# Modulation-weight and input-weight loads rearranged, one bias row moved between engines, one wait added

## The chip, the cores and the metric

One Trainium2 chip, all 8 cores. Every core runs the same program on its own 256 of the 2048 tokens, with its own copy of all weights, and no core waits for another. The metric is device time in microseconds (us) of the slowest core.

## What is computed

One layer on x (2048 x 1024) with a conditioning vector c (1024), all in float32:

```
mod = silu(c) @ w_ada + b_ada          # 3072 values: shift, scale, gate
h = layer_norm(x) * (1 + scale) + shift
xa, ga, u, v, gb = split(h @ w_in)     # five blocks of 512 columns
ya = pool_mixer(xa, w_pool) * pool_scale * silu(ga)      # causal windows 2, 4, 8, 16
yb = gelu(u) * (w_sgu @ layer_norm(gelu(v)) + b_sgu) * silu(gb)   # chunks of 128 tokens
y = concat(ya, yb) @ w_out
out = layer_norm(2**0.25 * x + gate * y) * ln_g + ln_b
```

## The kernel before, in words

Every core reads about 30 MB of weights once, as float32. Precision is kept by splitting each weight and activation tile into a high part (ScalarE copies to float32r: `high_a`, L417, for the first weights, `high_b`, L427, for the others) and a low part (VectorE subtracts: `low_a`, L571, `low_b`, L576). TensorE then makes three products for each pair of tiles (`product`, L808 to L810).

**Loads.** SyncE issues nearly all loads, one after another from one program, so a load that must wait for its buffer holds back all behind it. There are three streams. The modulation tiles `mods` are 12 loads of 1 MB into three slots (`load_m`): m0 to m7 hold shift and scale columns, m8 to m11 the gate. The first weights `w_a` (columns v, u, gb, ga of `w_in`) are eight tiles a0 to a7 of 1 MB in three slots (`load_a`); a0 and a7 are loaded as two halves of 512 KB, the others by one load each, whose rows are 8 KB. The weights `w_b` are twelve units b0 to b11 of 512 KB in six slots (`load_b`): b0 to b3 are the xa columns of `w_in`, b4 to b11 the rows of `w_out`. The order on SyncE is x, m0, a0, m1, a1, ... m7, a7, b0, b1, a table of small weights (`smalls`), b2, m8, b3, b4, b5, m9, b6, b7, m10, b8, b9, b10, m11, b11. `GATES_AFTER` says after which b units the four gate tiles stand.

**Opening.** VectorE takes the statistics of x for the halo and two token tiles. GpSimd makes the reciprocal deviation (a power, L356) and the offset (L359). ScalarE normalises (L482), TensorE transposes.

**Phase A.** For each of the eight tiles VectorE multiplies the two rows of m_k with silu(c) and sums them (`mods_of`, L600), ScalarE makes h, both split a_k, and TensorE multiplies.

**After phase A** each engine runs a fixed list. ScalarE: `high_b(0)`, gelu of v, `high_b(1)`, gelu of u, silu of gb, `high_b(2)`, the normalisation of v (L457), `high_b(3)`, silu of ga (L516), copies of xa, `high_b(4)` and so on. VectorE: statistics of v, `low_b(0)`, `low_b(1)`, `low_b(2)`, the gate products, one half of gate tile m8, `low_b(3)`, the other half, `y_sgu`, `y_low_of(2)`, `y_low_of(3)`, `low_b(4)`, `low_b(5)`, window sums, further `low_b`, `y_pool`, `y_low_of(0)`, `y_low_of(1)`, and the pieces of the output (`z_piece`, L707 on). TensorE: four xa units, with the product with w_sgu (L915) ahead of the third, then the output units, which need `low_b` and `y_low`, then the output by pieces.

**The gate.** The first 512 gate columns are summed by VectorE (m8, m9), the other 512 by TensorE out of m10 and m11 into four strips of 32 equal rows (`gate_strips`, L958). The bias row `b_gate` enters the first strip by a matmul with ones (L952). ScalarE copies the strips to SBUF (L546), a matmul with ones sums them over the partitions (L971), and a copy divides by 32.

Of the kernel before, what the change touches and what calls it, by code (L numbers as in the profile page):

```python
# [45 lines left out]
A_COUNT = sum(A_PARTS)  # L46
A_HALVES = (0, KT - 1)
COPIED_ACT, COPIED_DVE = (0, 1, 2, 3, 6, 7), (4, 5)
# [11 lines left out]
STRIPS, STRIP = 4, 32  # L60
GATES_AFTER = (2, 5, 7, 10)
SMALLS = 2 * G * P + G * HALO + G
# [22 lines left out]
def hybrid_layer(nc, x, x_halo, mods, w_a, w_b, vectors, rows, smalls, out):  # L85
# [3 lines left out]
    with ExitStack() as ctx:  # L89
# [3 lines left out]
        def sem(name):  # L93
            return ctx.enter_context(nc.semaphore(name))
# [101 lines left out]
        gate_strips_done, gate_parts_ready = sem("gate_strips_in_psum"), sem("gate_strips_copied")  # L196
        b_gate_landed = sem("b_gate_landed")
        gate_rows, gate_ready = sem("gate_rows_in_psum"), sem("gate_rows_ready")
# [43 lines left out]
        def wait_landed_a(eng, k, half):  # L242
            if k in A_HALVES or not half:
                uses = [i for i in range(k % A_LAND, k + 1, A_LAND) if i in A_HALVES or not half]
                eng.wait_ge(a_landed[k % A_LAND][half], len(uses) * 16)

# [39 lines left out]
        def _(sp):  # L286
# [10 lines left out]
            def load_a(k):  # L297
                if k >= A_LAND:
                    wait_split_a(sp, k - A_LAND)
                if k in A_HALVES:  # L300
                    for half in range(2):
                        cut = slice(half * D, (half + 1) * D)
                        sp.dma_start(a_land(k)[:, cut], w_a[k][:, cut]).then_inc(a_landed[k % A_LAND][half], 16)
                else:
                    sp.dma_start(a_land(k), w_a[k]).then_inc(a_landed[k % A_LAND][0], 16)

# [17 lines left out]
            load_b(1)  # L324
            sp.dma_start(small[:, :], smalls).then_inc(small_landed, 16)
            for n in range(2, B_UNITS):
                load_b(n)
                for pair, unit in enumerate(GATES_AFTER):
                    if unit == n:
                        load_m(KT + pair)  # L330
# [234 lines left out]
        def _(dve):  # L565
# [174 lines left out]
            for j in X_ORDER:  # L740
                x_stats_of(j)
            dve.wait_ge(c_row_ready, 2)

            def copy_turned(k):
# [27 lines left out]
            y_sgu()  # L772
            y_low_of(2)
            y_low_of(3)
            low_b(4)
            low_b(5)
# [13 lines left out]
            y_low_of(1)  # L790
            low_b(11)
            dve.wait_ge(ln_landed, 32)
            last_of_tile = [max(n for n, p in enumerate(OUT_PIECES) if p[0] == j) for j in range(TILES)]
# [9 lines left out]
        def _(pe):  # L803
# [142 lines left out]
            def gate_strips(nth):  # L946

                pair = GATE_PAIRS_DVE + nth
                if nth == 0:
                    pe.wait_ge(gb_silu, PAIRS)  # L950
                    pe.wait_ge(b_gate_landed, 16)
                    mm(bank[0:STRIP, STRIPS_BANK, :], ones[0:1, 0:STRIP], gate_bias[:, :], start=True, stop=False,  # L952
                       skip_group_check=True)
                wait_landed_m(pe, KT + pair)
                tile = mF[:, (KT + pair) % M_SLOTS, :, :].rearrange("p s d -> p (s d)")
                for i in range(STRIPS):
                    k = nth * STRIPS + i
                    last = mm(bank[i * STRIP:(i + 1) * STRIP, STRIPS_BANK, :], csilu[:, k:k + 1].broadcast_to([P, STRIP]),  # L958
                              tile[:, half_cols(i)], start=(nth == 0 and i > 0), stop=(nth == 1), skip_group_check=True)
                last.then_inc(gate_strips_done, 1)  # L960

            def gate_as_rows(half):
# [6 lines left out]
                else:  # L969
                    pe.wait_ge(gate_parts_ready, 1)  # L970
                    last = mm(bank[:, GATE_BANKS[1], :], ones[:, :], gate_parts, start=True, stop=True)  # L971
# [78 lines left out]
```

## Time and profile before

| | |
|---|---|
| three runs shown | 129.42, 129.43, 124.04 us, median 129.42 |
| profiled execution | 124.49 us |
| its slowest core, first to last instruction | 122.7 us (core 3); the eight cores 120.1 to 122.7 us |
| busy share of TensorE, VectorE, ScalarE, GpSimd | 83%, 80%, 50%, 21% |
| loads | 30.01 MB read, mean 253 GB/s over the span |
| chain that ended last | TensorE 36%, DMA 31%, VectorE 16%, ScalarE 8% |
| granted TensorE clock, mean of the cores | 0.957 to 0.981 of full speed |

The profile lists each instruction with its start and length in us from the start of the core's span, and in brackets how long its engine had been idle before it and what ended that wait. A load is listed at its issue; the issue view adds how long after it the data had landed. Shares of busy time are means over stages with different limits, so a stage is read from its own stretch.

### The profile page before, as it was taken

What the parts mean: (1) busy time and instruction counts of PE and PEld (TensorE: products, weight loads), DVE (VectorE), ACT (ScalarE), POOL (GpSimd) and SP (SyncE); (2) the same over time, 40 slices, a digit from 0 to 9 for tenths busy, and PEclk for the clock granted to TensorE, in tenths of its full rate; (3) what the DMA queues carried; (4) which work ended last, traced back from release to release, by engine and by line L of the source; (5) the groups of instructions that cost most, each with busy time, mean ns of one, the idle gap of its engine ahead of it and who ended that gap; (6) DMA issues with size and microseconds to landing.
All of it is one profiled execution on the core that took longest, in us unless ns stands there. A gap on an engine that the chain in (4) does not pass through costs nothing.

```text
span 122.7 us, 1756 instructions; the slowest of 8 cores (120.1 to 122.7 us)
## 1 busy us (share of the span) xinstructions
PE 101.6 (83%) x637; PEld 87.2 (71%) x637; DVE 98.1 (80%) x186; ACT 61.9 (50%) x103; POOL 25.5 (21%) x32
## 2 busy tenths in 40 slices
PE   0676569989799999895999999997999999999200
PEld 0516358979598989694989989996888385789100
DVE  0658479786898987878979999999999963659991
ACT  3447593634554635416099999877700272113010
POOL 2034400000000000000002810699600000005970
PEclk9999999999999999999999999999999999999955
DMA  2899999999999999999999999995792630000224
GB/s 39 207 339 323 288 326 323 328 366 320 360 368 342 320 336 355 347 288 272 345 318 305 350 362 335 334 327 222 216 402 100 200 142 5 0 3 0 85 85 171
DMA packets 6574, 31.17 MB, mean 254 GB/s; under 512 B 748, under 2 KB 1044, under 8 KB 4390
## 3 DMA queue, kind: packets, MB, share of 16 engines
q1 hardware_dynamic: 6512, 31.04, 75.6%
q8 instruction: 5, 0.08, 0.3%
q14 instruction: 3, 0.02, 0.1%
q10 hardware_dynamic: 54, 0.02, 0.1%
HBM read 30.01 MB, written 1.05 MB: 253 GB/s over the span
## 4 chain that ended last, share of the span: by engine, by line
PE 36%; DMA 31%; DVE 16%; ACT 8%; issue 3%; POOL 2%; DVEq 1%; SPq 1%; ACTq 0%
DMA w_float<-in_w_a 24%; PE banks L808 10%; PE banks L810 9%; PE banks L809 9%; DMA x<-in_x 6%; ACT w_high L417 5%; DVE w_low L571 4%; DVE x_norm L708 2%; DVE w_ada L600 2%; DVE x_norm L720 2%; DVE gate_b L707 2%; PE banks L958 2%; PE banks L915 1%; PE banks L939 1%; ACT x_norm_turned L431 1%
## 5 line engine op out<-in xcount | busy, mean ns | idle before, releaser
L808 PE MATMUL banks<-h_high,w_high 128*128 128x256 f32 (+1 forms) x128 | 36.8, 287 | 0.0
L809 PE MATMUL banks<-h_low,w_high 128*128 128x256 f32 (+1 forms) x128 | 36.3, 283 | 0.0
L810 PE MATMUL banks<-h_high,w_low 128*128 128x256 f32 (+1 forms) x128 | 36.3, 283 | 0.0
L417 ACT ACTIVATE w_high<-w_float 128x1024 fp32r<-128x1024 f32 (+1 forms) x20 | 17.3, 881 | 19.5 <-DMA w_float<-in_w_a 19.5
L571 DVE TENSOR_TENSOR w_low<-w_float,w_high 128x1024 fp32r<-128x1024 f32 (+1 forms) x20 | 20.0, 1010 | 7.4 <-ACT w_high L417 7.3
L808 PEld LDWEIGHTS banks<-h_high,w_high 128*128 128x128 f32 x128 | 24.4, 191 | 0.8 <-issue 0.2
L809 PEld LDWEIGHTS banks<-h_low,w_high 128*128 128x128 f32 x128 | 24.3, 190 | 0.6 <-issue 0.2
L810 PEld LDWEIGHTS banks<-h_high,w_low 128*128 128x128 f32 x128 | 24.3, 190 | 0.0
L600 DVE SCALAR_TENSOR_TENSOR w_ada<-w_ada,c_row 128x1024 f32<-128x1024 f32 x20 | 23.8, 1218 | 0.0
L576 DVE TENSOR_TENSOR w_low<-w_float,w_high 128x1024 fp32r<-128x1024 f32 x12 | 15.5, 1308 | 1.2 <-ACT w_high L427 1.2
L808 PE MATMUL banks<-w_high,y_high 128*128 128x512 f32 (+1 forms) x40 | 14.7, 367 | 0.7 <-issue 0.7
L375 POOL TENSOR_TENSOR v_rstd<-v_var_eps,minus_half 128x4 f32<-128x4 f32 x2 | 2.9, 1471 | 53.4 <-DVE v_var_eps L631 53.4
L810 PE MATMUL banks<-w_high,y_low 128*128 128x512 f32 (+1 forms) x40 | 14.0, 350 | 0.0
L809 PE MATMUL banks<-w_low,y_high 128*128 128x512 f32 (+1 forms) x40 | 14.0, 349 | 0.0
L427 ACT ACTIVATE w_high<-w_float 128x1024 fp32r<-128x1024 f32 x12 | 12.5, 1060 | 0.7 <-DMA w_float<-in_w_b 0.6
L808 PE MATMUL banks<-w_high,h_high 128*128 128x512 f32 x16 | 7.4, 466 | 4.5 <-DVE h_low L624 3.4
L808 PEld LDWEIGHTS banks<-w_high,y_high 128*128 128x128 f32 x40 | 7.5, 188 | 3.8 <-issue 2.8
L809 PEld LDWEIGHTS banks<-w_low,y_high 128*128 128x128 f32 x40 | 7.5, 188 | 1.2 <-issue 0.2
L810 PEld LDWEIGHTS banks<-w_high,y_low 128*128 128x128 f32 x40 | 7.5, 188 | 1.1
L808 PEld LDWEIGHTS banks<-w_high,h_high 128*128 128x128 f32 x16 | 3.2, 202 | 6.4 <-DVE w_low L571 5.6
L451 ACT ACTIVATE y_high<-x_norm_turned 128x512 fp32r<-128x512 f32 x4 | 2.5, 633 | 9.4 <-DVE x_norm_turned L691 8.2
L437 ACT ACTIVATE h_high<-x_norm_turned,mod_cols 128x272 fp32r<-128x272 f32 x8 | 4.9, 606 | 4.2 <-DVE mod_cols L607 4.1
(112 smaller groups left out, 148.3 us busy)
## 6 DMA issues: line engine op xcount, KB each, us to landing
w_ada<-in_mods SPq DMA_DIRECT2D x11, 1024.0 KB, 14.7
w_float<-in_w_a SPq DMA_DIRECT2D x6, 1024.0 KB, 14.9
w_float<-in_w_b SPq DMA_DIRECT2D x12, 512.0 KB, 10.7
w_float<-in_w_a SPq DMA_DIRECT2D x4, 512.0 KB, 12.8
x<-in_x SPq DMA_DIRECT2D x2, 512.0 KB, 6.9
w_ada<-in_mods SPq DMA_DIRECT2D x2, 512.0 KB, 9.1
w_ada<-in_rows SPq DMA_DIRECT2D x2, 512.0 KB, 4.3
out<-x_norm SPq DMA_DIRECT2D x3, 256.0 KB, 2.0
```

Source lines behind the costliest of these rows:

```text
L375: gp.tensor_tensor(vrs[:, j, :], vve[:, j, :], minus_half[:, :], ALU.pow).then_inc(v_rstd, 1)
L417: nc.scalar.activation(a_split(k)[0][:, cut], a_land(k)[:, cut], ACT.Copy).then_inc(w_high, 1)
L427: nc.scalar.activation(b_split(n)[0], b_land(n), ACT.Copy).then_inc(w_high, 1)
L437: high = nc.scalar.activation(hH[:, k, :], xT[:, k, :], ACT.Identity, bias=shift, scale=scale)
L451: nc.scalar.activation(pair_of(yH, pair), pair_of(y, pair), ACT.Copy).then_inc(y_high, 1)
L571: vec.tensor_tensor(low, a_land(k)[:, part_cols(k, part)], high.bitcast(F32), ALU.subtract).then_inc(w_low, 1)
L576: vec.tensor_tensor(low, b_land(n), high.bitcast(F32), ALU.subtract).then_inc(w_low, 1)
L600: vec.scalar_tensor_tensor(out=block_of, in0=block_of, scalar=1.0, in1=c_row[:, :], op0=ALU.mult, op1=ALU.mult, accum_out=total).then_inc( ...
L707: dve_steps.then(dve, vec.tensor_tensor(tmp, bank[:, out_bank, 0:width], gateB[:, cut], ALU.mult))
L808: mm(to, sh, mh, start=start, stop=False, **check)
L809: mm(to, sh, ml, start=False, stop=False, **check)
L810: return mm(to, sl, mh, start=False, stop=stop, **check)
```

## The change

Four edits, and one exchange of two steps:

1. Each w_a tile comes in two loads of half its columns (4 KB of each 8 KB row). From the fourth tile on, each half waits only for the same half of the tile that had the slot before.
2. The first gate tile m8 is requested right after `smalls`, ahead of b2 (it was behind b2).
3. The matmul that put the b_gate row into the strips goes. VectorE adds 32 times the row to one row of the copied strips, after its last `low_b`, and the summing matmul waits for that.
4. VectorE waits, before the first modulation tile, until GpSimd has made all three x offsets.
5. On VectorE `low_b(4)` moves ahead of `y_low_of(3)`.

```diff
-A_HALVES = (0, KT - 1)
-GATES_AFTER = (2, 5, 7, 10)
+GATES_AFTER = (1, 5, 7, 10)
...
         def wait_landed_a(eng, k, half):
-            if k in A_HALVES or not half:
-                uses = [i for i in range(k % A_LAND, k + 1, A_LAND) if i in A_HALVES or not half]
-                eng.wait_ge(a_landed[k % A_LAND][half], len(uses) * 16)
+            eng.wait_ge(a_landed[k % A_LAND][half], (k // A_LAND + 1) * 16)
...
             def load_a(k):
-                if k >= A_LAND:
-                    wait_split_a(sp, k - A_LAND)
-                if k in A_HALVES:
-                    for half in range(2):
-                        cut = slice(half * D, (half + 1) * D)
-                        sp.dma_start(a_land(k)[:, cut], w_a[k][:, cut]).then_inc(a_landed[k % A_LAND][half], 16)
-                else:
-                    sp.dma_start(a_land(k), w_a[k]).then_inc(a_landed[k % A_LAND][0], 16)
+                for half in range(2):
+                    if k >= A_LAND:
+                        before = k - A_LAND
+                        wait_split_a(sp, before, (half + 1) * A_PARTS[before] // 2 - 1)
+                    cut = slice(half * D, (half + 1) * D)
+                    sp.dma_start(a_land(k)[:, cut], w_a[k][:, cut]).then_inc(a_landed[k % A_LAND][half], 16)
...
             sp.dma_start(small[:, :], smalls).then_inc(small_landed, 16)
+            assert GATES_AFTER[0] == 1
+            load_m(KT)
             for n in range(2, B_UNITS):
...
             dve.wait_ge(c_row_ready, 2)
+            dve.wait_ge(x_offset, NX)
...
             y_low_of(2)
+            low_b(4)
             y_low_of(3)
-            low_b(4)
             low_b(5)
...
             low_b(11)
+            dve.wait_ge(gate_parts_ready, 1)
+            dve.wait_ge(b_gate_landed, 16)
+            vec.scalar_tensor_tensor(out=gate_parts[0:1, :], in0=gate_bias[:, :], scalar=float(STRIP), in1=gate_parts[0:1, :],
+                                     op0=ALU.mult, op1=ALU.add).then_inc(gate_bias_added, 1)
             dve.wait_ge(ln_landed, 32)
...
-                    pe.wait_ge(b_gate_landed, 16)
-                    mm(bank[0:STRIP, STRIPS_BANK, :], ones[0:1, 0:STRIP], gate_bias[:, :], start=True, stop=False,
-                       skip_group_check=True)
...
-                              tile[:, half_cols(i)], start=(nth == 0 and i > 0), stop=(nth == 1), skip_group_check=True)
+                              tile[:, half_cols(i)], start=(nth == 0), stop=(nth == 1), skip_group_check=True)
...
-                    pe.wait_ge(gate_parts_ready, 1)
+                    pe.wait_ge(gate_bias_added, 1)
```

## Rows read from the trace of the kernel before

**Rows 1.** Spans and mean granted clock of two cores.

```profile
core 3: 122.7 us, clock 0.974
...
core 6: 122.6 us, clock 0.981
```

**Rows 2.** Windows, core 3: stretch, length, busy by engine, clock, DMA share, GB/s.

```profile
10.40:15.40 5.00, 3.54 (x20) 3.10 (x21) 3.31 (x9) 2.83 (x5) 2.26 (x2) 1.00 1.04 312
20.00:44.00 24.00, 22.79 (x165) 21.25 (x164) 20.11 (x32) 12.22 (x16) 0.00 (x0) 1.00 0.99 342
53.50:58.30 4.80, 3.40 (x26) 3.08 (x26) 3.50 (x7) 2.51 (x3) 0.00 (x0) 1.00 0.96 270
...
70.00:78.00 8.00, 8.00 (x63) 7.52 (x62) 7.76 (x13) 8.00 (x20) 1.36 (x3) 1.00 1.00 349
```

**Rows 3.** Timeline of ScalarE, core 3: start, length, idle time before it in brackets.

```profile
22.48 1.06 ACT L417 ACTIVATE w_high<-w_float 128x1024 fp32r<-128x1024 f32 x1 [2.90 <-DMA w_float<-in_w_a]
...
54.64 1.06 ACT L417 ACTIVATE w_high<-w_float 128x1024 fp32r<-128x1024 f32 x1 [4.26 <-DMA w_float<-in_w_a]
```

**Rows 4.** Chain of waits, core 6, around 70 us: start, length, what.

```profile
57.24 12.84 DMA w_float<-in_w_b
```

**Rows 5.** Timeline of ScalarE, core 6: the high part of b2, idle time before.

```profile
70.10 1.06 ACT L427 ACTIVATE w_high<-w_float 128x1024 fp32r<-128x1024 f32 x1 [1.20 <-DMA w_float<-in_w_b]
```

**Rows 6.** Timeline of VectorE, core 6: low_b(2), second output piece.

```profile
71.20 1.23 DVE L576 TENSOR_TENSOR w_low<-w_float,w_high 128x1024 fp32r<-128x1024 f32 x1 [1.50 <-ACT w_high L427]
...
108.45 0.69 DVE L707 TENSOR_TENSOR gate_b<-banks,c_row 128x512 f32<-128x512 f32 x1 [1.45 <-PE banks L810]
```

**Rows 7.** Timeline of ScalarE, core 3: the high part of b2.

```profile
70.09 1.06 ACT L427 ACTIVATE w_high<-w_float 128x1024 fp32r<-128x1024 f32 x1
```

**Rows 8.** Timeline of VectorE, core 3: low_b(2), y_low_of(1), second output piece.

```profile
71.17 1.23 DVE L576 TENSOR_TENSOR w_low<-w_float,w_high 128x1024 fp32r<-128x1024 f32 x1 [0.19 <-ACT w_high L427]
...
100.66 0.68 DVE L697 TENSOR_TENSOR y_low<-x_norm_turned,y_high 128x512 fp32r<-128x512 f32 x1
...
108.58 0.69 DVE L707 TENSOR_TENSOR gate_b<-banks,c_row 128x512 f32<-128x512 f32 x1 [1.45 <-PE banks L810]
```

**Rows 9.** Timeline of SyncE, core 3: issue of b2 and m8.

```profile
58.54 0.33 SPq L312 DMA_DIRECT2D w_float<-in_w_b  x1
...
58.91 0.43 SPq L295 DMA_DIRECT2D w_ada<-in_mods  x1
```

**Rows 10.** Issues of b2 and m8, core 3: KB, us to landing.

```profile
w_float<-in_w_b SPq DMA_DIRECT2D x1, 512.0 KB, 9.6
...
w_ada<-in_mods SPq DMA_DIRECT2D x1, 1024.0 KB, 12.0
```

**Rows 11.** Timeline of SyncE, core 6: issue of m8.

```profile
57.62 0.67 SPq L295 DMA_DIRECT2D w_ada<-in_mods  x1
```

**Rows 12.** Issue of m8, core 6: KB, us to landing.

```profile
w_ada<-in_mods SPq DMA_DIRECT2D x1, 1024.0 KB, 14.9
```

**Rows 13.** Timeline of TensorE, core 3, after the xa units.

```profile
85.11 0.47 PE L808 MATMUL banks<-w_high,y_high 128*128 128x512 f32 x1 [0.72 <-issue]
...
95.43 1.04 PE L952 MATMUL banks<-b_gate_row,ones 1*32 1x512 f32 x2
...
101.71 0.40 PE L808 MATMUL banks<-w_high,y_high 128*128 128x512 f32 x1
...
106.13 1.02 PE L971 MATMUL banks<-u_gelu,ones 128*128 128x512 f32 x2
```

**Rows 14.** Timeline of ScalarE, core 3: copy of the strips.

```profile
104.07 0.60 ACT L546 ACTIVATE u_gelu<-banks 128x512 f32<-128x512 f32 x1 [0.43 <-PE banks L958]
```

**Rows 15.** Timeline of the opening, core 3: GpSimd and ScalarE.

```profile
9.01 0.56 POOL L356 TENSOR_TENSOR x_rstd<-x_var_eps,minus_half 128x1 f32<-128x1 f32 x1 [1.74 <-DVE x_var_eps L591]
...
11.39 1.48 POOL L356 TENSOR_TENSOR x_rstd<-x_var_eps,minus_half 128x1 f32<-128x1 f32 x1 [1.46 <-DVE x_var_eps L591]
...
13.78 1.52 ACT L482 ACTIVATE x_norm<-x,x_offset,x_rstd 128x512 f32<-128x512 f32 x2 [2.17 <-POOL x_offset L359]
```

More of the change, by code:

```diff
@@ L196, in hybrid_layer @@
         gate_strips_done, gate_parts_ready = sem("gate_strips_in_psum"), sem("gate_strips_copied")
-        b_gate_landed = sem("b_gate_landed")
+        b_gate_landed, gate_bias_added = sem("b_gate_landed"), sem("gate_bias_added")
         gate_rows, gate_ready = sem("gate_rows_in_psum"), sem("gate_rows_ready")
```

## The prediction

> **What bounds the kernel now.** I read the spans first: core 3 is the slowest with 122.7 us and core 6 is 0.1 behind [rows 1], so both have to be followed. Then the windows. From 20 to 44 us the DMA share is 0.99 at 342 GB/s [rows 2]: the queue is never empty there, and phase A runs at the pace of the loads. ScalarE shows it as well: it stood idle for 2.90 us before the second w_a tile and for 4.26 before the seventh [rows 3].
>
> Next I looked for the point where the loads hand the pace to the engines. That point is b2. On core 6 the chain of waits itself runs through its load: issued at 57.24, landed 12.84 later at 70.08 [rows 4]. ScalarE waited 1.20 us for it before the high part of b2 at 70.10, and VectorE 1.50 before the low part at 71.20 [rows 5, 6]. On core 3 ScalarE came to the same step at 70.09 and did not wait [rows 7].
>
> What comes after is rigid. From the low part of b2 to the second output piece it is 108.58 - 71.17 = 37.41 us on core 3, which did not wait for the load, and 108.45 - 71.20 = 37.25 on core 6, which did [rows 6, 8]. So b2 acts as a starting gun: the end lies 52.6 us behind the high part of b2 on core 3 and 52.5 on core 6 [rows 1, 5, 7].
>
> **The change, part by part.**
>
> *The gate tile ahead of b2.* Loads land in the order of their issue. On core 3 b2 was issued at 58.54 and landed after 9.6, at 68.1; m8 at 58.91 and landed after 12.0, at 70.9 [rows 9, 10]. The two change places behind the same `smalls`, and the queue is full, so the last of the pair lands when the last one did: b2 at about 70.9 on core 3, where ScalarE wants it at 70.09, and on core 6 at 57.62 + 14.9 = 72.5, where it already started at 70.10 because of this load [rows 5, 7, 10, 11, 12]. The high part of b2 starts 0.8 later on core 3 and 2.4 later on core 6. Behind it on ScalarE are queued the normalisation of v, `high_b(3)` and the silu of ga, on which the w_sgu product waits; behind the low part on VectorE is everything to the end. SyncE passes m8's wait at once, since it is for the sums of m5, which VectorE makes two tiles earlier. Issued sooner, m8 fills no hole, as there is none. The first use of m8 comes after `low_b(2)`, so nobody gains from having it sooner.
>
> *TensorE's savings.* The bias matmul takes 1.04 us and the idle time before the first output unit is 0.72, which `low_b(4)` ahead of `y_low_of(3)` removes [rows 13]. Together that is 1.8 us of TensorE's path, but VectorE's list is as long as before, and `y_low_of(1)` ends at 100.66 + 0.68 = 101.34, while the product that needs it starts at 101.71 [rows 8, 13]. TensorE can come forward by 0.37 and then waits for VectorE, which is what is late next. I take -0.3, bounds -0.4 and 0.
>
> *The added step on VectorE.* No row has one partition; the nearest is a product 512 columns wide, 0.69 us [rows 8]. Bounds 0.1 and 0.7; I take 0.7. ScalarE has the strips at 104.07 + 0.60 = 104.67 [rows 14], so the add ends at about 105.4, and TensorE's summing matmul starts at 106.13 [rows 13]: covered with 0.7 to spare. What is queued behind it is the first output piece; VectorE was idle for 1.45 before the second one [rows 8], which takes in the delay. Price 0. With the cover gone it would be 0.7.
>
> *The wait in the opening.* GpSimd's power took 0.56 us alone and 1.48 beside VectorE's modulation product; ScalarE was idle for 2.17 until the last offset [rows 15]. With the wait the power at 11.39 may take 0.56 as well, which brings the last offset forward by 0.9 at least; queued behind the waiting VectorE are the modulation sums of tile 0, which ran beside it and now start about as much later. But the second w_a tile lands at 22.4 by the loads alone, and TensorE runs dry before it [rows 3]. Gain or loss is gone there: price 0, bounds -0.2 and +0.2.
>
> *The w_a tiles in halves.* Six more loads on SyncE, issued while it waits anyway: 0. The first half reaches ScalarE about 1.5 us sooner (half of 1.05 MB at 342 GB/s). At a6 on core 3, where ScalarE was idle for 4.26, that could bring TensorE's last tile forward by about 1 us [rows 3]; but a later b2 is waited for all the same, so it is worth 0.
>
> The cost is the rate. Half a tile is rows of 4 KB out of 8 KB. The trace has two stretches of it: a0 in the opening, where 10.4 to 15.4 us ran at 312 GB/s, and a7, where 53.5 to 58.3 us ran at 270, against 342 with whole tiles [rows 2]. The bytes moved would have taken 5.0 x 312 / 342 = 4.56 and 4.8 x 270 / 342 = 3.79 us, so a split tile lost 0.44 and 1.01 us. The b units, as large but with their rows end to end, ran beside the gate tiles at 349 from 70 to 78 us [rows 2] and lost nothing. Six more split tiles therefore cost between 0 and 6.1 us on the queue, all of it ahead of b2. The two stretches where w_a itself moves in halves disagree by a factor of two, a7 is the nearer of them (mid-stream, behind a whole mods tile), and the b units pull the other way: I take 0.5 a tile, 3.0 in all.
>
> The Trainium skill, "DMA: Bandwidth & Descriptors", section "Rules for kernel authors", asks for at least 1 MiB per DMA for full bandwidth, which speaks against this edit. The b units at 349 GB/s do not bear it out as a rule on size alone, the stretch of a7 does; by the rule the sum has 6.1 for this term, by the b units 0.
>
> **The sum.** Core 3: +0.8 + 3.0 - 0.3 = +3.5. Core 6: +2.4 + 3.0 - 0.3 = +5.1. The profiled execution took 124.49 us, 1.8 more than its span, so 128.0 from core 3 and 129.6 from core 6. That core 6 lags at b2 may not come back on the same core, and I take 128.5. The sum stands against 124.49, near the lowest run shown (124.04); the median shown is 129.42, 4.9 above it.
>
> **The rivals.**
>
> *Halves at full rate (only the gate tile counts).* For it: the b units' 349 GB/s. Against: the 270 of a7. Core 3 ends at +0.5, core 6 at +2.1: 125.0 to 126.6.
>
> *Every half pays as a7 did.* For it: a7 is the same form of load in mid-stream, and each a tile would stand behind a whole mods tile as a7 does. Against: a0 lost less than half as much. Core 3 +0.8 + 6.1 - 0.3 = +6.6, core 6 +8.2: 131.1 to 132.7. The rule of 1 MiB per DMA in the Trainium skill, "DMA: Bandwidth & Descriptors", "Rules for kernel authors", would have it so.
>
> *Not slower: b2 still lands in time.* If the stream came forward by 0.8 us on core 3 and 2.4 on core 6, b2 would not be waited for. Then the earlier a6 (up to 1.0) and the 0.3 count: 124.49 - 1.3 = 123.2. It decides at b2's landing against 70.1 us. Against it: a DMA share of 0.99, so there is no idle time in the stream to win.
>
> *The wait on the offsets does not do what it says.* GpSimd may be no faster with VectorE idle; the opening stays as it is, and the total changes by nothing, since the loads cover it.
>
> **How the numbers follow.** Chances: forecast (0.2 to 0.8 us a tile) 0.40, halves at full rate 0.34, every half as a7 0.16, not slower 0.10. The fourth rival changes no total. The range leaves out most of "not slower" and the upper half of "as a7": 124.8 to 131.9. The forecast's own range is 126.2 (core 3, 0.2 a tile) to 131.4 (core 6, 0.8). About 2%, here 2.5 us, is what a measurement of this kernel tells from no change. Over 127.0 lie most of the forecast (0.34), all of "as a7" (0.16) and a late core of the full-rate case (0.05): slower 0.55. The full-rate case and most of "not slower" lie within: 0.41. Faster would need an end below 122.0, for which no row has a price: 0.04.
>
> **What would show it.** The landing of b2 behind that of m8, and idle time of ScalarE before the high part of b2 on all cores; 37 us again from `low_b(2)` to the second output piece; a wait of TensorE for `y_low_of(1)`; GB/s between 20 and 44 us near 342 (full rate), 316 (forecast) or 294 (as a7; a pair of tiles, 2.1 MB, takes 6.1 us at 342 GB/s and then 0.5 or 1.0 more). The prediction is wrong if the stream keeps 342 GB/s, or if b2 lands before ScalarE comes to it.

## The result

The change made the kernel slower. In the first comparison the changed kernel took 131.56 us in the median (four executions, 130.52 to 131.98) and the kernel before 127.17 (124.04 to 129.43): ratio 1.057, interval 1.037 to 1.078. The ratio does not set the two medians against each other: it goes by two executions of the changed kernel, 131.28 and 131.98, and the two shorter ones of the kernel before, 124.04 and 124.92. In all four executions of the changed kernel two to six cores showed a granted TensorE clock of 0.82 to 0.88. The clocks of the four executions of the kernel before are not on record, but wherever they are, executions of 125.0 us and less had all cores above 0.9, and those of 129.5 and more had cores under 0.9. Run again later, the changed kernel had executions with all cores above 0.93 as well: four of 127.62 to 128.92 us, ratio 1.034, interval 1.029 to 1.038. The forecast of 128.5 us was 1.032 of the execution it was summed against.

So there are two things to explain: what costs 3.4% at the same clock, and where the rest came from. Spans of the first profiled execution (131.28 us) by core, with the mean granted clock:

```profile
core 2: 129.6 us, clock 0.821
...
core 4: 127.8 us, clock 0.824
...
core 6: 125.0 us, clock 0.963
core 7: 127.4 us, clock 0.964
```

In the profiled execution of the kernel before, all cores stood between 0.957 and 0.981. The page of the slowest core shows the clock in 40 slices of 3.2 us, in tenths, and then the shares of the chain that ended last:

```profile
PEclk9999998887588888888888888888888888888865
...
PE 52%; DMA 28%; DVE 11%; SPq 3%; issue 1%; ACT 1%; DVEq 1%
```

The clock falls in the seventh slice (about 20 us, in phase A, while TensorE is working) and stays low to the end. TensorE holds 52% of the chain, where it held 36% before. The windows of the same core (stretch, length, busy by engine, clock, DMA share, GB/s) give the level:

```profile
20.00:44.00 24.00, 20.46 (x126) 18.98 (x125) 16.96 (x27) 9.27 (x12) 0.00 (x0) 0.77 0.97 304
...
80.00:100.00 20.00, 20.00 (x119) 18.57 (x118) 19.79 (x30) 10.62 (x22) 9.69 (x8) 0.81 0.62 228
```

0.81 is neither of TensorE's two levels: 0.81 of 2.4 GHz is 1.94, between 1.2 and 2.4. From 80 to 100 us TensorE has no free moment. On core 7 of the same execution, at full clock in that stretch, it has 1.54 us of them:

```profile
80.00:100.00 20.00, 18.46 (x117) 16.57 (x117) 19.79 (x30) 10.95 (x23) 9.70 (x8) 1.00 0.65 229
```

The loads of core 2 run at 304 GB/s from 20 to 44 us, against 342 on core 3 before [rows 2].

Timelines of core 2 (start, length, idle time before in brackets), ScalarE at the high part of b2:

```profile
74.58 1.06 ACT L424 ACTIVATE w_high<-w_float 128x1024 fp32r<-128x1024 f32 x1 [1.13 <-DMA w_float<-in_w_b]
```

VectorE at `low_b(2)`, at the added step, and at the second output piece:

```profile
75.67 1.22 DVE L573 TENSOR_TENSOR w_low<-w_float,w_high 128x1024 fp32r<-128x1024 f32 x1 [1.82 <-ACT w_high L424]
...
110.76 0.68 DVE L792 SCALAR_TENSOR_TENSOR u_gelu<-b_gate_row,u_gelu 1x512 f32<-1x512 f32 x1 [3.77 <-ACT u_gelu L543]
...
115.30 0.69 DVE L704 TENSOR_TENSOR gate_b<-banks,c_row 128x512 f32<-128x512 f32 x1 [1.81 <-PE banks L812]
```

VectorE on core 7 of the same execution, whose clock was 0.964, at the same two steps:

```profile
76.09 1.23 DVE L573 TENSOR_TENSOR w_low<-w_float,w_high 128x1024 fp32r<-128x1024 f32 x1 [2.52 <-ACT w_high L424]
...
113.16 0.69 DVE L704 TENSOR_TENSOR gate_b<-banks,c_row 128x512 f32<-128x512 f32 x1 [1.14 <-PE banks L812]
```

From `low_b(2)` to the second piece it is 39.63 us on core 2 and 37.07 on core 7, in one execution, beside 37.41 and 37.25 before [rows 6, 8]. All six cores at 0.82 to 0.84 took 39.6 to 40.3 for it, the two at 0.96 took 37.07.

The same views of the changed kernel at full granted clock, from the later profiled execution (127.62 us, slowest core 1). Its page:

```profile
span 125.9 us, 1764 instructions; the slowest of 8 cores (123.9 to 125.9 us)
...
PEclk9999999999999999999999999999999999999955
...
DMA 49%; DVE 29%; ACT 6%; PE 6%; issue 4%; SPq 2%; DVEq 1%; ACTq 0%
```

ScalarE, core 1, at the high part of b2:

```profile
73.50 1.06 ACT L424 ACTIVATE w_high<-w_float 128x1024 fp32r<-128x1024 f32 x1 [1.48 <-DMA w_float<-in_w_b]
...
100.42 0.63 ACT L448 ACTIVATE y_high<-x_norm_turned 128x512 fp32r<-128x512 f32 x1 [9.01 <-DVE x_norm_turned L688]
```

VectorE, core 1, at `low_b(2)`, `low_b(10)`, `y_low_of(1)`, the added step and the second output piece:

```profile
74.59 1.22 DVE L573 TENSOR_TENSOR w_low<-w_float,w_high 128x1024 fp32r<-128x1024 f32 x1 [1.75 <-ACT w_high L424]
...
102.81 1.22 DVE L573 TENSOR_TENSOR w_low<-w_float,w_high 128x1024 fp32r<-128x1024 f32 x1 [1.04 <-ACT w_high L424]
103.95 0.68 DVE L694 TENSOR_TENSOR y_low<-x_norm_turned,y_high 128x512 fp32r<-128x512 f32 x1
...
107.79 0.68 DVE L792 SCALAR_TENSOR_TENSOR u_gelu<-b_gate_row,u_gelu 1x512 f32<-1x512 f32 x1 [2.01 <-ACT u_gelu L543]
...
111.67 0.69 DVE L704 TENSOR_TENSOR gate_b<-banks,c_row 128x512 f32<-128x512 f32 x1 [1.14 <-PE banks L812]
```

With the slowest core before [rows 1, 7, 8] the ends come apart as follows (us, differences of the rows' starts):

| stretch | before, core 3 | forecast, core 3 | changed, core 2, clock 0.82 | changed, core 1, clock 0.975 |
|---|---|---|---|---|
| high part of b2 starts | 70.09 | +3.8 | +4.5 | +3.4 |
| `low_b(2)` to second output piece | 37.41 | -0.3 | +2.2 | -0.3 |
| second piece to the end | 14.1 | 0 | +0.2 | +0.1 |
| span | 122.7 | 126.2 | 129.6 | 125.9 |

At full clock the two terms of the sum are there in their sizes, and DMA is 49% of the chain. At 0.82 the middle stretch, forecast 0.3 shorter, is 2.2 longer. Core 1 is no exception: on all eight cores of that later execution ScalarE waited for b2, 0.78 to 1.80 us, and the middle stretch was 37.06 to 37.09 us.

Where the loads lose it is seen at full clock too. SyncE, core 1:

```profile
55.89 0.45 SPq L292 DMA_DIRECT2D w_ada<-in_mods  x1
60.38 0.96 SPq L307 DMA_DIRECT2D w_float<-in_w_b  x2
```

Issues of that core between 53 and 57 us (KB, us to landing), with m8:

```profile
w_ada<-in_mods SPq DMA_DIRECT2D x1, 1024.0 KB, 16.1
```

Its chain of waits (start, length, what):

```profile
17.41 18.23 DMA w_float<-in_w_a
...
38.02 18.44 DMA w_float<-in_w_a
...
59.22 1.15 DVE w_low L568
60.38 13.10 DMA w_float<-in_w_b
```

m8 is issued at 55.89 and lands at 72.0, b2 at 60.38 and lands at 73.5: b2 is behind m8, as forecast. b2 is issued as soon as VectorE has split the last part of the w_a tile whose slot it takes (59.22 + 1.15). The delay of the w_a tiles thus reaches b2 by its issue (60.38 against 58.54 [rows 9]), and m8 ahead of it in the queue by its flight (13.1 against 9.6 [rows 10]).

### The profile page after: what moved, and what is told of

The parts are those of the page before. It is cut to its first block, busy times and chain, and to the rows that moved or that the text cites. A ratio compares the mean times of both kernels' runs of the same rounds, so it can differ in the third digit from the quotient of the medians.

```text
span 129.6 us, 1764 instructions; the slowest of 8 cores (125.0 to 129.6 us)
## 1 busy us (share of the span) xinstructions
PE 110.1 (85%) x635; PEld 97.0 (75%) x635; DVE 99.3 (77%) x187; ACT 62.5 (48%) x103; POOL 23.9 (18%) x32
## 2 busy tenths in 40 slices
DMA packets 7438, 31.17 MB, mean 241 GB/s; under 512 B 844, under 2 KB 1140, under 8 KB 6022
## 4 chain that ended last, share of the span: by engine, by line
PE 52%; DMA 28%; DVE 11%; SPq 3%; issue 1%; ACT 1%; DVEq 1%
DMA w_float<-in_w_a 17%; PE banks L810 15%; PE banks L811 15%; PE banks L812 15%; DMA w_ada<-in_mods 11%; DVE x_norm L705 2%; DVE w_ada L597 2%; PE banks L957 2%; DVE w_low L568 2%; PE banks L917 2%; DVE x_norm L717 2%; DVE gate_b L704 2%; PE banks L941 2%; SPq L300 1%; SPq L311 1%
## 5 line engine op out<-in xcount | busy, mean ns | idle before, releaser
L810 PE MATMUL banks<-h_high,w_high 128*128 128x256 f32 (+1 forms) x128 | 39.6, 309 | 0.0
L811 PE MATMUL banks<-h_low,w_high 128*128 128x256 f32 (+1 forms) x128 | 39.0, 304 | 0.0
L812 PE MATMUL banks<-h_high,w_low 128*128 128x256 f32 (+1 forms) x128 | 38.9, 304 | 0.0
L810 PEld LDWEIGHTS banks<-h_high,w_high 128*128 128x128 f32 x128 | 27.9, 218 | 0.7 <-issue 0.3
L811 PEld LDWEIGHTS banks<-h_low,w_high 128*128 128x128 f32 x128 | 27.9, 218 | 0.7 <-issue 0.3
L812 PEld LDWEIGHTS banks<-h_high,w_low 128*128 128x128 f32 x128 | 27.9, 218 | 0.0
L810 PE MATMUL banks<-w_high,y_high 128*128 128x512 f32 (+1 forms) x40 | 16.0, 399 | 0.0
L811 PE MATMUL banks<-w_low,y_high 128*128 128x512 f32 (+1 forms) x40 | 15.3, 382 | 0.0
L812 PE MATMUL banks<-w_high,y_low 128*128 128x512 f32 (+1 forms) x40 | 15.3, 382 | 0.0
L372 POOL TENSOR_TENSOR v_rstd<-v_var_eps,minus_half 128x4 f32<-128x4 f32 x2 | 2.9, 1471 | 58.3 <-DVE v_var_eps L628 58.3
L811 PE MATMUL banks<-w_low,h_high 128*128 128x512 f32 x16 | 7.3, 453 | 0.0
```

The source lines that it names most:

```text
L372: gp.tensor_tensor(vrs[:, j, :], vve[:, j, :], minus_half[:, :], ALU.pow).then_inc(v_rstd, 1)
L810: mm(to, sh, mh, start=start, stop=False, **check)
L811: mm(to, sh, ml, start=False, stop=False, **check)
L812: return mm(to, sl, mh, start=False, stop=stop, **check)
```

## The experiments

Ratios are to the kernel before, on the same chip and in the same series; "full" means that every core's mean granted clock was above 0.9. The kernel before had a full median of 123.9 to 124.2 us in all series. A price in us is the ratio's excess over 1, times 124, unless medians are named. "Low executions" are those with at least one core under 0.9.

### The two large parts, alone and together

`halves`: edit 1 alone.

```diff
-                if k in A_HALVES:
...
-                else:
-                    sp.dma_start(a_land(k), w_a[k]).then_inc(a_landed[k % A_LAND][0], 16)
+                for half in range(2):
...
+                    cut = slice(half * D, (half + 1) * D)
+                    sp.dma_start(a_land(k)[:, cut], w_a[k][:, cut]).then_inc(a_landed[k % A_LAND][half], 16)
```

> Before, with all w_a tiles in two loads, and nothing else of the change. Theory (each split tile loses 0.4 to 0.5 us on a full queue): the last mods tile m7 lands 2.5 to 3.5 us later than before (mean of the cores 55.7), the stretch 20 to 44 us runs at about 320 GB/s, the high part of b2 starts about 2 us later, time 126 to 127.5 at full clock. Rival (halves cost nothing, the gate tile does it all): 342 GB/s, 124 to 125. Rival (every half pays as a7 did, 1.0): m7 6 us later, 130. Rival on the clock (the split is what brings the low granted clock): cores at 0.82 to 0.84 in every run; if not, they show the clocks of the kernel before.

Measured: ratio 1.031 (1.025 to 1.036), full median 127.4 us. Windows, core 1:

```profile
10.00:20.00 10.00, 8.37 (x35) 7.36 (x36) 7.51 (x18) 7.79 (x16) 1.05 (x3) 1.00 1.00 324
20.00:44.00 24.00, 20.36 (x149) 19.04 (x147) 18.31 (x29) 10.18 (x14) 0.00 (x0) 1.00 0.99 304
```

ScalarE, core 1, at the high part of b2:

```profile
72.95 1.06 ACT L422 ACTIVATE w_high<-w_float 128x1024 fp32r<-128x1024 f32 x1
```

The DMA engines are as busy as before (0.99) and move 304 GB/s instead of 342; over the eight cores it is 304 to 337, mean 320, against 341 to 346, mean 343. The last modulation tile m7 lands at 59.5 us in the mean of the cores instead of 55.7, later by 3.8, where 2.5 to 3.5 was expected. ScalarE does not wait for b2 here, on none of the eight cores; on core 1, the slowest, it comes to it 2.9 us later than on the slowest before (72.95 against 70.09) because phase A itself ends later. The halves alone cost 3.8 us by the ratio (3.1 to 4.5), 3.5 by the medians, and without a wait for b2.

`gate`: edit 2 alone.

```diff
-GATES_AFTER = (2, 5, 7, 10)
+GATES_AFTER = (1, 5, 7, 10)
...
             sp.dma_start(small[:, :], smalls).then_inc(small_landed, 16)
+            load_m(KT)
```

> Before, with the first gate tile requested ahead of b2, and nothing else of the change. Theory: b2 lands where m8 landed before (mean of the cores 70.5 instead of 67.4), ScalarE waits for it on nearly all cores, the high part of b2 starts 1 to 2.4 us later, and from the low part of b2 to the second output piece it stays 37.4: 125 to 126.6. Rival (it fills a hole in the queue or is hidden): 124 to 124.9.

Measured: ratio 1.020 (1.016 to 1.025), full median 126.7 us. ScalarE on core 3 of its profiled execution (that core's clock 0.971):

```profile
68.73 1.06 ACT L429 ACTIVATE w_high<-w_float 128x1024 fp32r<-128x1024 f32 x1 [1.23 <-DMA w_float<-in_w_b]
```

This core waits for b2 now, which it did not before [rows 7]; that the step still starts 1.4 us earlier than in those rows is because phase A ended sooner on this core in this execution. The price is 2.5 us by the ratio (1.9 to 3.1), at or above the upper end of the forecast's 0.8 to 2.4. The kept trace shows only part of it. It is of an execution of 130.56 us in which cores 0, 1, 6 and 7 stood at 0.82 to 0.83; three of its four cores at full clock wait for b2, 0.84 to 1.23 us.

VectorE on core 1 of that execution, whose clock was 0.825, at `low_b(2)` and at the second output piece:

```profile
72.36 1.23 DVE L578 TENSOR_TENSOR w_low<-w_float,w_high 128x1024 fp32r<-128x1024 f32 x1 [0.58 <-ACT w_high L429]
...
114.21 0.69 DVE L709 TENSOR_TENSOR gate_b<-banks,c_row 128x512 f32<-128x512 f32 x1 [2.00 <-PE banks L812]
```

That is 41.85 us, on the four low cores 41.55 to 41.86, and 37.25 to 37.40 on the other four. From b2 on this kernel differs from the one before only in where m8 stands, so the low clock lengthens the stretch by some 4 us without any other edit of the change.

`halves_gate`: edits 1 and 2 together, nothing else.

> Before, with the w_a tiles in strided halves and the gate tile ahead of b2, and none of the three small edits. Theory on the time: 128.4 to 129 where all cores have 0.95 or more of the clock, that is the changed kernel without its 0.3. On the clock, theory that the small edits bring the low level (0.82 to 0.84): cores at it in about a quarter of the executions, as with the kernel before (8 of 34 so far); theory that the two load edits bring it: in most executions, as with the changed kernel (9 of 10 so far).

Measured: ratio 1.039 (1.033 to 1.045), full median 129.1 us. 4.8 us, and not 3.8 + 2.5 by the single ratios: with the halves ScalarE is late on its own account, which covers part of the wait for m8. In its profiled execution, all cores at 0.959 to 0.983, ScalarE waits for b2 on every core, 0.98 to 1.90 us, and from `low_b(2)` to the second output piece it is 37.23 to 37.27.

### Why halves are slower

`halves_contig`: the halves, stored end to end, so that each load of 512 KB reads one block.

```diff
-                        sp.dma_start(a_land(k)[:, cut], w_a[k][:, cut])
+                        sp.dma_start(a_land(k)[:, cut], w_a[k][half])
...
-        "w_a": np.concatenate([v, u, gb, ga], axis=2),
+        "w_a": np.concatenate([v, u, gb, ga], axis=2).reshape(KT, P, 2, D).transpose(0, 2, 1, 3),
```

> As the run with all w_a tiles in two loads, but each half lies end to end in memory (rows of 4 KB next to each other instead of 4 KB out of 8). Theory that the layout costs (a row read in two visits): as the kernel before, 342 GB/s from 20 to 44 us, 124 to 125. Theory that the size of a load or of its rows costs: as the strided halves, about 320 GB/s and 126 to 127.5.

Measured: ratio 0.998 (0.995 to 1.001), full median 123.5 us. Windows, core 1:

```profile
20.00:44.00 24.00, 21.07 (x150) 19.34 (x150) 20.09 (x31) 12.28 (x16) 0.00 (x0) 1.00 0.99 338
```

As many loads, of the same size, in the same number of packets (7438 on both pages), and the whole cost is gone: 335 to 341 GB/s on the eight cores, and m7 lands at 56.1 in their mean. The size of a load is not what costs; it is where its rows lie.

`halves_pad`: halves of 4 KB rows again, but the rows of w_a 8448 bytes apart instead of 8192.

```diff
-        "w_a": np.concatenate([v, u, gb, ga], axis=2),
+        "w_a": np.concatenate([v, u, gb, ga, np.zeros((KT, P, 64), np.float32)], axis=2),
```

> All w_a tiles in two strided halves as in the first run, but with 64 unused columns of zeros at the end of each w_a row in memory, so that rows lie 8448 bytes apart instead of 8192. Theory that the distance of 8192 bytes is what costs: as the kernel before, 342 GB/s from 20 to 44 us. Theory that any gap between the 4 KB pieces costs: as the strided halves, 3% over the kernel before.

Measured: ratio 1.018 (1.010 to 1.027), full median 126.3 us. Windows, core 1:

```profile
10.00:20.00 10.00, 8.01 (x47) 7.29 (x48) 7.76 (x18) 7.78 (x16) 1.47 (x2) 1.00 0.99 298
20.00:44.00 24.00, 21.34 (x148) 19.80 (x146) 18.76 (x30) 11.20 (x16) 0.00 (x0) 0.93 0.99 331
```

In mid-stream most of the rate is back (331, against 304 and 338; in the mean of the eight cores 333, against 320 and 339): there the distance of 8192 bytes between rows is the larger part of the cost, and the gaps are the smaller. In the opening, though, the padded kernel runs at 298 where the unpadded one ran at 324 (means 304 and 323). Why it loses there no run shows. It is part of why only some 40% of the time comes back: at these means the 10 us of the opening lose some 0.6 us of the 2.2 that stay; the rest is not split up.

The Trainium skill, "DMA: Bandwidth & Descriptors", section "Rules for kernel authors", asks for at least 1 MiB per DMA. These runs do not bear that out for loads of 512 KB in a full queue: end to end they keep 338 GB/s and the time. The section "Latency and other measured facts" of the same page tells of HBM rows at large power-of-two distances being slow (207 GB/s at 512 KiB, 103 at 4 MiB) and of padding the distance; here half rows at a distance of 8 KB already run slower, 304 GB/s against 331. Whether it is the same effect no run shows.

### The small edits

`bias`: edits 3 and 5 (VectorE adds the row, `low_b(4)` first).

```diff
+            vec.scalar_tensor_tensor(out=gate_parts[0:1, :], in0=gate_bias[:, :], scalar=float(STRIP), ...
...
-                    mm(bank[0:STRIP, STRIPS_BANK, :], ones[0:1, 0:STRIP], gate_bias[:, :], start=True, stop=False,
```

> Before, with the b_gate row added by VectorE and low_b(4) ahead of y_low_of(3), no wait on the offsets. Theory on the time: 0.2 to 0.4 us below the kernel before. On the clock, theory that a TensorE with less idle time brings the low level: cores at 0.82 to 0.84 in half of the executions or more; otherwise about a quarter.

Measured: ratio 0.999 (0.996 to 1.003).

`offset`: edit 4 alone.

```diff
             dve.wait_ge(c_row_ready, 2)
+            dve.wait_ge(x_offset, NX)
```

> Before, with the wait of VectorE on the x offsets alone. Theory on the time: no change (the loads of phase A cover the opening), 123.6 to 124.2. On the clock, theory that this wait brings the low level, since it moves TensorE's start: cores at 0.82 to 0.84 in half of the executions or more; otherwise about a quarter.

Measured: ratio 1.001 (0.998 to 1.004).

`small_edits`: edits 3, 4 and 5 together.

> Before, with the b_gate row added by VectorE, low_b(4) ahead of y_low_of(3) and the wait on the x offsets; loads as before. Theory: TensorE comes forward until it waits for y_low_of(1), from low_b(2) to the second output piece 37.1 instead of 37.4, time 0.2 to 0.4 us below the kernel before, which is too little to tell. Rival (TensorE's 1.8 us count in full): 1.8 us below. Rival (the added wait and step cost something): above the kernel before by 0.5 or more. If one of these three edits brings the low granted clock, most executions show it.

Measured: ratio 1.002 (0.998 to 1.006). None of the three has a time of its own that can be measured at full clock. In a later execution of the kernel with the wait alone (`offset_fourth`, below), GpSimd on core 3 in the opening:

```profile
9.69 0.56 POOL L356 TENSOR_TENSOR x_rstd<-x_var_eps,minus_half 128x1 f32<-128x1 f32 x1 [0.70 <-DVE x_var_eps L591]
```

and ScalarE, core 3, at the second w_a tile:

```profile
21.52 1.06 ACT L417 ACTIVATE w_high<-w_float 128x1024 fp32r<-128x1024 f32 x1 [3.54 <-DMA w_float<-in_w_a]
```

The power takes 0.56 us instead of 1.48 [rows 15] on all eight cores (1.48 to 1.58 before), and ScalarE waits 3.54 us for the load instead of 2.90 [rows 3]. In the mean of the cores the wait is 3.7 us instead of 3.1, and the step starts at 21.7 in both kernels: what the opening wins, the loads take. The Trainium skill, "SBUF — State Buffer", section "SBUF: two separate sides", tells of a port pair that VectorE and GpSimd lock in turn; the 1.48 beside VectorE and the 0.56 without it agree.

### The change again, and without one part

`after_whole`: the change, with a1 to a6 in whole loads.

> The changed kernel with w_a tiles a1 to a6 in one load each again. Theory: only the gate tile's price is left, less 0.3 for TensorE's savings: 124.7 to 126.3 at full clock, from low_b(2) to the second output piece 37.1. Rival (the split is the smaller part): 126.5 or more. Rival on the clock (any kernel meets the low state, whatever the change): clocks spread over runs and dies as with the kernel before.

Measured: one full execution, 125.3 us; three low ones, 129.5 to 130.2. Near `gate`, as edits 2 to 5 should be; one execution is too few for more.

`after_again`: the change, unaltered.

> The changed kernel as it is, timed again beside the kernel before. Theory (the terms add and the granted clock is a matter of the execution): in an execution whose cores all have 0.95 or more, 128 to 129.7 us, 3.5 to 4.7% over the kernel before; executions with cores at 0.82 to 0.84 lie 2 to 3 us above. Rival (the change itself takes the clock down): no execution at full clock among six. Rival (the terms multiply): over 130 at full clock.

Measured: one full execution, 128.4 us; five low ones, 130.6 to 132.6 us.

`after_third`: the change, unaltered.

> The changed kernel a third time. If the wait on the offsets (or the change as a whole) raises the odds of a granted clock under 0.9, again most of its executions have such cores (9 of 10 so far) and take 130.5 to 132.5 us; if its 9 of 10 were chance, about 3 in 10. At full granted clock 128.4 us, 3.5% over the kernel before.

Measured: four full executions, 127.62 to 128.92 us, ratio 1.034 (1.029 to 1.038); two low ones, 130.9 and 131.4.

### Does the change bring on the low clock?

By then 9 of 10 executions of the changed kernel had been low. The edit with no time of its own was the suspect, as kernels with the wait on the offsets had been low more often than those without.

`offset_again`, `offset_third`, `offset_fourth`: the kernel before with edit 4 alone, three times more (diff as in `offset`).

> Before, with the wait on the x offsets alone, a second time. Theory (the wait brings the low clock): cores at 0.82 to 0.84 in half of the executions or more. Rival: in about a quarter, as with the kernel before (13 of 57). Time at full clock unchanged, 123.6 to 124.4, in either case.

> The kernel before with the wait on the x offsets alone. Question: does this wait raise the share of executions in which some cores show a granted clock under 0.9? So far 12 of 24 executions of this kernel had such cores, against 12 of 40 of the kernel before beside them. Theory 'the wait raises the odds': half or more of its executions here, and clearly fewer of the kernel before (about 3 in 10). Theory 'chance, or the chip': the same share in both. Either way about 124.2 us where all cores run at 0.95 or more.

> The same kernel once more, to double the count: the kernel before with the wait on the x offsets alone. 'The wait raises the odds': half or more of its executions with cores under 0.9; 'chance, or the chip': the share of the kernel before, about 3 in 10. About 124.2 us at full granted clock.

Measured: full times as before (ratios 0.998, 1.003, 1.001, all intervals within 0.995 and 1.007). Low were 7 of 12, 7 of 12 and 7 of 13.

`after_no_offset`, `after_no_offset_again`: the change without edit 4.

```diff
             dve.wait_ge(c_row_ready, 2)
-            dve.wait_ge(x_offset, NX)
```

> The changed kernel without VectorE's wait on the x offsets. Theory (the wait is what brings the low granted clock: kernels with it showed cores at 0.82 to 0.84 in 28 of 47 executions, kernels without in 27 of 98): about a quarter of the executions at the low level, median 128.5 to 129. Rival (the level is drawn without regard to the edits, the 9 of 10 of the changed kernel being chance or the sum of all edits): most executions at the low level, median above 130.5. At full clock the time is that of the changed kernel, 128 to 129.5, in either case.

> The changed kernel without the wait on the x offsets, a second time. If the wait raises the odds, fewer of its executions than of the whole change have cores under 0.9 (3 of 6 so far); if the rest of the change raises them, as many. At full granted clock 128.4 us, ratio 1.035.

Measured: ratios 1.035 (1.030 to 1.040) and 1.034 (1.029 to 1.040), so the wait adds nothing to the time at full clock. Low were 3 of 6 and 2 of 6.

| kernel | low executions |
|---|---|
| before, beside the `offset` runs | 17 of 62 |
| before with the wait (four runs of it) | 26 of 49 |
| the change (three runs) | 11 of 16 |
| the change without the wait (two runs) | 5 of 12 |
| every kernel run here with the wait | 51 of 90 |
| every kernel run here without it, where the clocks are on record | 44 of 151 |

The wait goes with more low executions, about 5 in 10 instead of 3. I had this suspicion from the first half of these counts; the two last runs alone, 14 of 25 against 5 of 22 beside them, say the same. How it would do that no trace shows, and the split of the change with and without the wait (11 of 16, 5 of 12) is too small to tell the parts apart. Single kernels stray far: `halves_contig`, without the wait, was low in 5 of 10, the last run of the change, with it, in 2 of 6. I take it as likely and not as shown.

### A version that beats both

`best`: halves end to end, edits 3 to 5, m8 behind b2 as before, and on ScalarE `high_b(10)` and `high_b(11)` ahead of `y_high_of(0)`.

```diff
-            y_high_of(0)
-            y_high_of(1)
             high_b(10)
             high_b(11)
+            y_high_of(0)
+            y_high_of(1)
```

> A combination: w_a halves that lie end to end in memory, the b_gate row by VectorE, low_b(4) ahead of y_low_of(3), the wait on the x offsets, m8 behind b2 as before, and on ScalarE the high parts of b10 and b11 ahead of y_high_of(0) (ScalarE stood idle 8 us there). Theory (after low_b(2) VectorE is late at y_low_of(1), by the 1.04 us that it waits for b10's high part): from low_b(2) to the second output piece 36.0 to 36.4, time 1.0 to 1.7 us below the kernel before. Rival (another step is late at once): less than 0.5 us below.

Measured: ratio 0.987 (0.980 to 0.994), full median 122.4 us. Low were 5 of 8.

`best_no_offset`: the same without edit 4.

> The combination that was faster than the kernel before (halves end to end, bias row by VectorE, low_b(4) ahead, high parts of b10 and b11 ahead of y_high_of(0)) without the wait on the x offsets. Theory on the time: 122.1 to 123 at full clock, since the opening is covered either way. Theory on the clock (the wait brings the low level): a quarter of the executions at it, where the combination with the wait had 5 of 8. Rival: half or more.

Measured: ratio 0.981 (0.978 to 0.983), full median 122.0 us: clear of 1, if by a little under 2%. Low were 2 of 6. VectorE, core 0 (120.3 us, the slowest), at `low_b(2)`, at the steps that stood at 102.81 and 103.95 above, and at the second output piece:

```profile
69.88 1.22 DVE L571 TENSOR_TENSOR w_low<-w_float,w_high 128x1024 fp32r<-128x1024 f32 x1 [0.18 <-ACT w_high L422]
...
97.12 1.22 DVE L571 TENSOR_TENSOR w_low<-w_float,w_high 128x1024 fp32r<-128x1024 f32 x1
98.25 0.69 DVE L692 TENSOR_TENSOR y_low<-x_norm_turned,y_high 128x512 fp32r<-128x512 f32 x1
...
106.06 0.69 DVE L702 TENSOR_TENSOR gate_b<-banks,c_row 128x512 f32<-128x512 f32 x1 [1.14 <-PE banks L809]
```

The forecast had named `y_low_of(1)` as what is late next for TensorE. In the changed kernel VectorE stands idle for 1.04 us just ahead of it, waiting for a high part that ScalarE could have made in the 9.01 us in which it waited itself (both rows above). With the two steps exchanged the 1.04 is gone and the stretch from `low_b(2)` to the second output piece is 36.18 us instead of 37.08. b2 comes earlier as well (`low_b(2)` at 69.88; before, 71.17 on its slowest core). The exchange was not run alone; what is put down to it is the 0.9 us of this stretch.

## Why the prediction went wrong where it did

**The step that failed: the base of the sum, and the rigid stretch in it.** "The sum stands against 124.49" put all terms on one execution whose cores stood at 0.957 to 0.981, and left the 4.9 us up to the median shown, 129.42, without a term. "What comes after is rigid" then took 37.41 us from `low_b(2)` to the second output piece, less 0.3, as fixed. It is 37.08 in the changed kernel at such a clock and 39.63 on core 2 at 0.82; in `gate`, which has edit 2 alone, 41.55 to 41.86 at 0.82 to 0.83. Of the 3.3 us between the forecast for core 3 (128.0) and the profiled execution (131.28), this stretch makes 2.5, a later b2 0.7. No term, bound or rival had TensorE at a lower granted clock, though the spread of the runs before (124.04 to 129.43 us for one kernel) was on the table. Against 129.42, the sum's 128.5 is not even a loss: the forecast compared a changed kernel at full clock with a kernel before at either clock. All four first executions of the changed kernel fell on the low side; what decides that no run shows, the wait of edit 4 being no more than likely to have a part in it.

At full clock the total came out close, 128.3 us in the median of four against 128.5, and part of that is luck: the two load terms were each larger alone than forecast (3.8 for 3.0, 2.5 for 0.8 to 2.4) and overlap by about 1.5 us, which the sum did not have.

**What was late next** named one case and needed two. At full clock TensorE waits for `y_low_of(1)`, as forecast. TensorE's row for the product that needs it, on core 1 of the later execution:

```profile
104.69 0.50 PE L810 MATMUL banks<-w_high,y_high 128*128 128x512 f32 x1 [0.75 <-DVE y_low L694]
```

On core 2 of the first one VectorE ends `y_low_of(1)` at 105.17 + 0.69 = 105.86 and TensorE comes to that product at 107.39, without a wait:

```profile
107.39 0.43 PE L810 MATMUL banks<-w_high,y_high 128*128 128x512 f32 x1
```

There TensorE is the bound, and every product counts. So does every product saved, and a late b2 counts for less. On low cores on which ScalarE did not wait for b2 the stretch is 41.85 and 41.86 us in `gate` (cores 1 and 7) and 40.69 in `after_whole`, which has edits 3 to 5 on top: 1.2 us less, not the 0.3 of full clock. On low cores that waited 1.13 us or more it is 39.63 or 39.64, about 1.06 shorter than without a wait (the first execution of the change and `after_whole`): TensorE, still behind with earlier products, makes up for about 1 us of a late b2.

The Trainium skill, "TensorE: Matmul & The Clock Gate", section "Seeing it yourself", tells of a current limiter that takes a whole die to 13/16 of the clock. The level agrees (0.81). The extent does not: cores 6 and 7 stood at 0.96 beside 4 and 5 at 0.82 and 0.84, and of the 95 low executions whose clocks are on record 94 had whole pairs low (0 and 1, 2 and 3, and so on), 70 of them one pair alone.

**The gate tile ahead of b2** was right in its mechanism, and as large as its upper end: alone 2.5 us, forecast 0.8 to 2.4. With the halves all eight cores wait for b2, as "what would show it" said. Why the price alone lies at the upper end the one kept trace does not show; that the slowest core, with the latest b2, sets the end is the likely reason.

**The halves** were sized a little low: 3.0 forecast, about 3.5 by the full medians (127.4 - 123.9), 3.8 with an interval of 3.1 to 4.5 by the ratio. The 1.01 us a tile, the upper bound, was read from a stretch that ends before a7 has landed and begins before a6 has: on core 3 a6 landed at 54.6, m7 at 57.1 and the a7 halves some 14.5 us after their issue at 45.4, about 59.9, and the stretch is 53.5 to 58.3. The reason given for the range, a disagreement of a0, a7 and the b units, was the right place to look: the b units keep the rate because their rows lie end to end, and `halves_contig` does the same with w_a. That a later b2 alone carries the cost was wrong: without edit 2 ScalarE is late on its own. The two terms therefore overlap, 4.8 us together.

**TensorE's savings, the added step, the opening** came out at -0.2 to -0.3, 0 and 0 at full clock. The added step took 0.68 us and was covered: it ended at 108.47, and VectorE was still idle for 1.14 before the second output piece. The opening's gain was met by the loads. Its other effect, on how often the clock is low, was not looked for.

**The rivals.** Halves at full rate fell with 306 to 337 GB/s from 20 to 44 us on the eight cores of the later execution, mean 318, where the forecast had 316; every half as a7 fell with 3.5 us for the six tiles, where it had 6.1; b2 in time fell with ScalarE's waits. That the wait does nothing for GpSimd fell with 0.56.

## What to carry to other kernels

Before a large load is cut in two, look at how its rows lie in HBM: the same halves cost 3% as 4 KB pieces of 8 KB rows and nothing when stored end to end. Where runs of one kernel lie some per cent apart, look at the granted clock of every core, and make the sum once more with TensorE at its lower clock: the engine that waits in the one case can be the bound in the other. A stage that follows one late load as a rigid block is worth a look for the next wait inside it: two steps exchanged on an idle engine went with 0.9 us less in this stage, more than the 0.2 to 0.3 of the change's own edits there.

## What the runs showed of the hardware

- From 20 to 44 us, with 4 KB pieces of rows 8192 bytes apart in the stream (`halves`), the cores moved 304 to 337 GB/s (0 to 3: 304 to 315) with the DMA engines 0.98 to 1.00 busy; with the same pieces 8448 bytes apart 331 to 335, end to end 335 to 341.
- A granted clock of 0.81 can hold from 20 us to the end of one execution on two of a die's four cores, the other two at 0.96. Executions of the kernel before with such cores took 129.5 to 131.9 us, the others 123.3 to 125.0.
- At the low clock the change costs less: its low executions took 130.5 to 132.6 us. TensorE then sets the pace: in the rows above its savings count for more, and about 1 us of a late b2 is hidden behind it.
